# Attention scores of a hybrid layer stack: one f32 product replaced by three f32r products of split queries and keys

**Trace summary.** One profiled execution on the slowest core, in us unless ns is written; L12 is line 12 of the kernel. 1 busy time (PEld: TensorE's weight loads), 2 busy tenths in 40 slices (PEclk: granted clock), 3 DMA queues, 4 the chain that ended last, 5 costly groups with the idle time before them and its releaser, 6 DMA issues. The chain is left out here.

```text
span 2989.2 us, 36821 instructions
## 1 busy us (share of the span) xinstructions
PE 2758.0 (92%) x13163; PEld 2190.9 (73%) x13163; DVE 1586.3 (53%) x3227; ACT 1099.1 (37%) x2378; POOL 640.4 (21%) x528
## 2 busy tenths in 40 slices
PE   4799998999999799789998899996899999899999
PEld 2677887888888578678886677775787777667776
DVE  5555771555666466454444666664543331465564
ACT  2611221222222222334432555553522221366664
POOL 0004661544454200032322000000000000033332
PEclk7899999999999999899998899998899999999999
DMA  8215446444545455688886555563322223522221
GB/s 255 95 68 138 149 150 156 137 143 145 147 145 157 130 198 189 234 260 260 281 271 202 147 175 166 164 180 99 130 72 86 79 75 120 166 64 85 86 86 64
DMA packets 468474, 445.07 MB, mean 149 GB/s; under 512 B 157796, under 2 KB 366012, under 8 KB 466876
## 3 DMA queue, kind: packets, MB, share of 16 engines
q1 hardware_dynamic: 364788, 337.20, 38.2%
q10 hardware_dynamic: 103504, 105.51, 10.5%
HBM read 281.50 MB, written 162.70 MB: 149 GB/s over the span
## 5 line engine op out<-in xcount | busy, mean ns | idle before, releaser
L2842 PE MATMUL a_pg<-a_hT,a_whl 128*128 128x512 f32 x640 | 257.0, 402 | 3.4 <-DVE a_whl L878 3.4
L2843 PE MATMUL a_pg<-a_hT,a_whl 128*128 128x512 f32 x640 | 252.0, 394 | 0.0
L2844 PE MATMUL a_pg<-a_hT,a_whl 128*128 128x512 f32 x640 | 251.6, 393 | 0.0
L884 PE MATMUL p_g<-hT,w_hl 128*128 128x512 f32 x512 | 212.8, 416 | 0.0
L830 PE MATMUL pg<-hT,w_hl 128*128 128x512 f32 x512 | 206.2, 403 | 7.1 <-DVE w_hl L878 7.1
L832 PE MATMUL pg<-hT,w_hl 128*128 128x512 f32 x512 | 201.9, 394 | 0.0
L831 PE MATMUL pg<-hT,w_hl 128*128 128x512 f32 x512 | 201.7, 394 | 0.0
L886 PE MATMUL p_g<-hT,w_hl 128*128 128x512 f32 x512 | 200.8, 392 | 0.0
L885 PE MATMUL p_g<-hT,w_hl 128*128 128x512 f32 x512 | 200.3, 391 | 0.0
L2842 PEld LDWEIGHTS a_pg<-a_hT,a_whl 128*128 128x128 f32 x640 | 121.7, 190 | 42.1 <-DVE a_whl L878 11.4
L2844 PEld LDWEIGHTS a_pg<-a_hT,a_whl 128*128 128x128 f32 x640 | 121.7, 190 | 26.4
(11 more groups left out here) (521 smaller groups left out, 6848.8 us busy)
## 6 DMA issues: line engine op xcount, KB each, us to landing
s_wt<-s5w_d SPq DMA_DIRECT2D x64, 354.0 KB
w_raw<-in_ev_w_in SPq DMA_DIRECT2D x32, 512.0 KB, 5.5
s5w_d<-gate_sums SPq DMA_DIRECT2D x32, 512.0 KB, 3.0
vo_d<-e_stage ACTq DMA_DIRECT2D x64, 256.0 KB, 3.9
shared<-h_d SPq DMA_DIRECT2D x28, 512.0 KB, 4.1
arena<-in_ada_w SPq DMA_DIRECT2D x8, 1536.0 KB, 12.1
ada_w<-in_ada_w SPq DMA_DIRECT2D x32, 384.0 KB, 8.2
a_raw<-in_od_w_in SPq DMA_DIRECT2D x40, 256.0 KB, 3.5
```

The source lines that it names most:

```text
L884: nc.tensor.matmul(out, w(0, k), x(0, k), start=(k == 0), stop=False)
L2842: mm(bank, w[:, 0, k, :], x[:, 0, k, :], start=(k == 0), stop=False)
L2843: mm(bank, w[:, 0, k, :], x[:, 1, k, :], start=False, stop=False)
L2844: last = mm(bank, w[:, 1, k, :], x[:, 0, k, :], start=False, stop=(k == KC - 1))
```

**Old kernel.**

- median of 3 runs: 2992.31 us (2987.31 to 2993.15)
- profiled execution, its own time: 2991.0 us
- its span: 2989.2 us
- PE, PEld busy: 2758.0 us (92%), 2190.9 us (73%)
- DVE, ACT, POOL busy: 1586.3 (53%), 1099.1 (37%), 640.4 (21%) us
- granted clock of TensorE, mean: 0.962

**Computes.**

```python
def swa_layer(hn, positions, w_in, q_g, k_g, sinks, w_out):
    proj = hn @ w_in
    q, k, v, z = jnp.split(proj, [A_Q, A_Q + A_KV, A_Q + 2 * A_KV], axis=-1)
    q = rope_partial(rmsnorm(q.reshape(bsz, seq, A_HEADS, A_HEAD_DIM), q_g), positions)
    k = rope_partial(rmsnorm(k.reshape(bsz, seq, A_KV_HEADS, A_HEAD_DIM), k_g), positions)
    ...
    a = sliding_window_attention(q, k, v, sinks)
    return (a * jax.nn.silu(z)) @ w_out

    def block(j):          # in sliding_window_attention, one window of 128 queries
        ...
        s = jnp.einsum('bqkgd,bskd->bkgqs', qj, kj) * scale
        s = jnp.where(valid, s, -jnp.inf)
        p = jax.nn.softmax(jnp.concatenate([s, sink], axis=-1), axis=-1)[..., :-1]
        return jnp.einsum('bkgqs,bskd->bqkgd', p, vj)
```

**Modification.** The scores of a step become three products in f32r that add up in PSUM: rounded queries by rounded keys, rounded queries by the rest of the keys, the rest of the queries by rounded keys. In the projection stage ScalarE rounds each rotated query unit and VectorE forms the rest; both are stored, in q_d and ql_d, one unit later than before. The keys are split in the attention stage in five pieces, one ahead of the first scores and the others within steps 1, 9, 22 and 38. Two more query tiles are in flight, and some buffers are placed elsewhere.

```diff
--- before.py
+++ after.py
@@ -164,7 +164,7 @@
     m.cq_d = dram("cq_d", [D, SEQ])
     m.ck_d = dram("ck_d", [D, SEQ])
     m.vo_d = dram("vo_d", [NMC, P, MH, 2 * HD])
-    m.q_d = dram("q_d", [D, SEQ])
+    m.q_d, m.ql_d = dram("q_d", [D, SEQ]), dram("ql_d", [D, SEQ])
     m.k_d = dram("k_d", [AKV * AD, SEQ])
     m.v_d = dram("v_d", [SEQ, AKV * AD])
     m.z_d = dram("z_d", [D, SEQ])
...
@@ -2423,6 +2424,11 @@
         pair = [sb(f"a_pair{j}", [P, 2 * BT]) for j in range(2)]
         rst, swap = ([t[:, 0:BT], t[:, BT:2 * BT]] for t in pair)
         pick = sb("a_pick", [P, 2, P])
+        q_hi = [nc.alloc_sbuf_tensor_at(f"a_q_hi{j}", [P, BT], F32R, offset=m.gate_at + 4 * j * BT) for j in range(2)]
+        q_lo = [nc.alloc_sbuf_tensor_at(f"a_q_lo{j}", [P, BT], F32R, offset=at) for j, at in enumerate((m.rq_at, m.rinv_at))]
+        q_no = {nb: i for nb, i in rope_no.items() if KINDS[nb[0]] == "q"}
+        KS_ = len(rope_no) - len(q_no)
+        stores = lambda i: 16 * ((min(i, KS_) + 1 - i % 2) // 2 if i < KS_ else KS_ // 2) + 32 * (max(i - KS_, 0) // 2)
         qa_pair = sb("a_qa", [P, 2 * BT])
         qa = [qa_pair[:, BT * j:BT * (j + 1)] for j in range(2)]
         turn1 = sb("a_turned", [P, BT])
...
@@ -2490,9 +2497,15 @@
                     if KINDS[n] not in "qk":
                         return
                     i = rope_no[n, b]
-                    sp.wait_ge(roped, i + 1)
-                    dst = (m.q_d if KINDS[n] == "q" else m.k_d).rearrange("(i p) (b t) -> i p b t", p=P, b=NB)
-                    sp.dma_start(dst[PART[n], :, b], rst[i % 2][:]).then_inc(r_out[i % 2], 16)
+                    place = lambda d_: d_.rearrange("(i p) (b t) -> i p b t", p=P, b=NB)[PART[n], :, b]
+                    if KINDS[n] == "k":
+                        sp.wait_ge(roped, i + 1)
+                        sp.dma_start(place(m.k_d), rst[i % 2]).then_inc(r_out[i % 2], 16)
+                    else:
+                        sp.wait_ge(q_rounded, i - KS_ + 1)
+                        sp.dma_start(place(m.q_d), q_hi[i % 2][:].bitcast(F32)).then_inc(r_out[i % 2], 16)
+                        sp.wait_ge(q_rested, i - KS_ + 1)
+                        sp.dma_start(place(m.ql_d), q_lo[i % 2][:].bitcast(F32)).then_inc(r_out[i % 2], 16)
 
                 for j in range(4):
                     sp.dma_start(xt[0][j], hv[0, :, j]).then_inc(x0_in[j], 16)
@@ -2516,11 +2529,11 @@
                 for u, (n, b) in enumerate(order):
                     if n >= 2 and b == 0 and n + 2 < N:
                         weights(n + 2)
-                    if u >= 2:
-                        store(*order[u - 2])
+                    if u >= 3:
+                        store(*order[u - 3])
                     if u == SPREAD:
                         for j in range(2):
-                            sp.wait_ge(r_out[j], 16 * len(rope_no) // 2)
+                            sp.wait_ge(r_out[j], stores(len(rope_no) + j))
                         for i in range(2):
                             sp.dma_start(m.kT[:, i, P:], m.k_d[P * i:P * (i + 1)]).then_inc(k_in, 16)
                         sp.dma_start(m.gate[:], m.gate_d[1:2].broadcast_to([P, D])).then_inc(gate_in, 16)
@@ -2542,7 +2555,8 @@
                 sp.wait_ge(g_done, UNITS - 2)
                 sp.dma_start(m.vv[:, 1:], m.v_d.rearrange("(t p) c -> p t c", p=P)).then_inc(m.v_in, 16)
                 tile0 = lambda d_: d_.rearrange("(i p) (t c) -> t p i c", p=P, c=P)[0]
-                sp.dma_start(m.qt0[:], tile0(m.q_d)).then_inc(m.q_in, 16)
+                sp.dma_start(m.q_hi0[:].bitcast(F32), tile0(m.q_d)).then_inc(m.q_in, 16)
+                sp.dma_start(m.q_lo0[:].bitcast(F32), tile0(m.ql_d)).then_inc(m.q_in, 16)
                 for j in range(2):
                     sp.wait_ge(st_out[j], 16 * len([x for x, i in stage_no.items() if i <= stage_no[N - 1, 0] and i % 2 == j and KINDS[x[0]] == "z"]))
                 sp.dma_start(m.zt0[:], tile0(m.z_d)).then_inc(m.z_in, 16)
@@ -2601,6 +2615,15 @@
                             act.wait_ge(summed, i // NB)
                         nc.scalar.activation(q2[b], bank, ACT.Square).then_inc(g_read, 1)
 
+                def q_round(n, b):
+                    if KINDS[n] != "q":
+                        return
+                    i = rope_no[n, b]
+                    act.wait_ge(roped, i + 1)
+                    if i >= KS_ + 2:
+                        act.wait_ge(r_out[i % 2], stores(i))
+                    nc.scalar.copy(q_hi[i % 2][:], rst[i % 2]).then_inc(q_rounded, 1)
+
                 def v_turn(n, b):
                     if KINDS[n] != "v":
                         return
@@ -2647,6 +2670,7 @@
                         act.wait_ge(var_ready, 1)
                         nc.scalar.activation(root, var, ACT.Sqrt).then_inc(sd_ready, 1)
                     out(n, b)
+                    q_round(*order[u - 1])
                     v_turn(*order[u - 1])
                     if u == SPREAD + 1:
                         act.wait_ge(rq_turned, 1)
@@ -2749,12 +2773,23 @@
                     if i == 0:
                         v.wait_ge(tables, 1)
                     v.wait_ge(permuted[i % 2], 64 * (i // 2 + 1))
-                    if i >= 2:
-                        v.wait_ge(r_out[i % 2], 16 * (i // 2))
+                    if 2 <= i < KS_ + 2:
+                        v.wait_ge(r_out[i % 2], stores(i))
+                    if i >= KS_ + 2:
+                        v.wait_ge(q_rested, i - KS_ - 1)
                     dve.add(tt(turn1[:], swap[i % 2][:], rs_[:, ts_], ALU.mult))
                     L(tt(rst[i % 2][:], qa[i % 2], rc[:, ts_], ALU.mult))
                     tt(rst[i % 2][:], rst[i % 2][:], turn1[:], ALU.add).then_inc(roped, 1)
                     v.wait_ge(roped, i + 1)
+
+                def q_rest(n, b):
+                    if KINDS[n] != "q":
+                        return
+                    i = rope_no[n, b]
+                    v.wait_ge(q_rounded, i - KS_ + 1)
+                    if i >= KS_ + 2:
+                        v.wait_ge(r_out[i % 2], stores(i))
+                    tt(q_lo[i % 2][:], rst[i % 2], q_hi[i % 2][:].bitcast(F32), ALU.subtract).then_inc(q_rested, 1)
 
                 def scale_k(c):
                     b, i = c // 2, c % 2
@@ -2795,6 +2830,7 @@
                     if (n, b) in ((2, 1), (2, 3)):
                         angle_tables(b // 2)
                     rope(*order[u - 1])
+                    q_rest(*order[u - 2])
                     if (n, b) == (ROPED[-1] + 1, 2):
                         v.wait_ge(summed, len(ROPED))
                         v.wait_ge(roped, len(rope_no))
@@ -2802,7 +2838,8 @@
                     if (n, b) == (ROPED[-1] + 2, 1):
                         v.wait_ge(sd_ready, 1)
                         v.wait_ge(var_ready, 1)
-                        v.wait_ge(r_out[0], 16 * len(rope_no) // 2)
+                        for j in range(2):
+                            v.wait_ge(r_out[j], stores(len(rope_no) + j))
                         rsqrt_steps(nc, L, var, root, m.rinv[:], rst[0])
                         v.sem_inc(rinv_ready, 1)
                         for h in range(2):
@@ -2916,14 +2953,18 @@
     with ExitStack() as ctx:
         sb = lambda n, s, d=F32: ctx.enter_context(nc.sbuf_tensor(n, s, d))
         kT, vv, mask, first = m.kT, m.vv, m.mask, m.mask0
+        khl = [sb("b_k_hi", [P, 2, P + SEQ], F32R), nc.alloc_sbuf_tensor_at("b_k_lo", [P, 2, P + SEQ], F32R, offset=m.kT_at)]
+        q_hi = [m.q_hi0] + [nc.alloc_sbuf_tensor_at(f"b_q_hi{j}", [P, KC, P], F32R, offset=m.shared_at + 4 * (m.shared_used + j * D)) for j in range(2)]
+        q_lo = [m.q_lo0, nc.alloc_sbuf_tensor_at("b_q_lo1", [P, KC, P], F32R, offset=m.spare_at + 4 * D)]
+        pieces = (0, 2 * P, P + BT, P + 2 * BT, P + 3 * BT, P + 4 * BT)
+        SPLIT = {1: 1, 9: 2, 22: 3, 38: 4}
         rest = m.shared[:, m.shared_used:]
         cut = [rest[:, j * D:(j + 1) * D] for j in range(9)]
-        qt = [m.qt0[:]] + [x.rearrange("p (i c) -> p i c", i=KC) for x in cut[0:2]]
         zt = [m.zt0[:]] + [x.rearrange("p (i c) -> p i c", i=KC) for x in cut[2:4]]
         ht = cut[4:7]
-        sc = [x.rearrange("p (h c) -> p h c", h=4) for x in cut[7:9]] + [sb("b_sc", [P, 4, 2 * P])[:]]
+        sc = [x.rearrange("p (h c) -> p h c", h=4) for x in cut[7:9]] + [m.gate[:].rearrange("p (h c) -> p h c", h=4)]
         pT = [sb(f"b_pT{j}", [P, 2, 4, P]) for j in range(2)]
-        yf = [sb(f"b_y{j}", [P, 2, P]) for j in range(2)]
+        yf = [rest[:, 9 * D + 2 * P * j:9 * D + 2 * P * (j + 1)].rearrange("p (r c) -> p r c", r=2) for j in range(2)]
         yhl = [sb(f"b_yhl{j}", [P, 2, KC, P], F32R) for j in range(2)]
         sink = m.sink
         st = [sb(f"b_stat{j}", [P, 5, 4]) for j in range(3)]
...
@@ -2950,7 +2993,12 @@
                 def q_tile(t):
                     if t >= 3:
                         sp.wait_ge(s_done, 4 * (t - 2))
```

(59 more changed lines are left out.)

**Forecast.** It took PE to bound the attention stage: 64 steps gaining 0.14 us each, 9 us in all, less 2 us of added costs, made 7 us less, 2985 us, range 2968 to 3012.

**Outcome.** Change in run time: +3.9%.

| | before | after |
|---|---|---|
| median of 5 runs each | 2993.15 us (2987.31 to 2994.97) | 3110.05 us (3108.35 to 3111.99) |
| span of the profiled execution | 2989.2 us | 3106.1 us |
| PE busy | 2758.0 us (92%) | 2784.2 us (90%) |
| mean granted clock | 0.962 | 0.945 |

The ratio is 1.0391, with a 95% interval of 1.0380 to 1.0403: 117 us slower. The range forecast ended at 3012 us.

A forecast was written before the change was run, and what follows sets the result against it.

The forecast's parts named there:

- one more query tile to load ahead of the first scores, some 1 us: Start of the attention stage: loading an extra query tile before the first scores was to cost some 1 us.
- the overlap: Attention stage: of at most 4 us of added costs, including the extra query tile's load, 2 us may hide.
- The strongest way to the other side: Scores: loads and products of the halves cease to overlap, 1.58 us a step, 3029 us; slower in all had chance 0.26.
- shorten by 0.14 us: Attention stage, scores of each step: a gain of 0.14 us, 9 us in all over 64 steps.
- half of the 0.23 us of a 512-column product: Scores: a 256-column f32r product was estimated at 0.115 us, half of the 0.23 us for 512 columns.
- a gain of 0.18 by the products: Scores of a step: 6 pairs in 0.69 us, with 0.2 for filling and changing over 0.89, a gain of 0.18 us.
- about 1.0 us by proportion: Scores of a step: 12 weight loads were to keep PEld about 1.0 us, scaled from 0.73 us for 8.
- The cast and the subtraction of the first piece of the keys: Before the first scores of the attention stage: splitting the first piece of the keys was to take 1.3 us.
- The forecast that the new work in the projection hides: Projection stage: the added cast, subtraction and store of each query unit were to hide, with PE at nine tenths and more.
- the forecast took off 2: Attention stage: 2 us were subtracted from the 9 us gain for added costs of 4 us at most.

**Why the prediction was wrong, point by point.**

**The main cause.** The change makes every block's first scores wait for a second query tile (the rest that rounding leaves), and puts that tile's load in SyncE's program behind the store of an earlier output. SyncE works in order, so the load is issued only when that output has been added and stored, and it lands 7.0 us too late, for 13 of 16 blocks: 90.5 us of TensorE standing. With the load moved ahead of the store, where it follows the other two loads of its round, and nothing else different, the kernel takes 2987.24 us instead of 3110.05. With the load and its wait added alone to the kernel before, it takes 3111.43 us instead of 2990.52.

**Why this load and not the old one.** The old query tile stands at the same place of the loop, but it has three buffers and is the one of block t+3 when the output of block t-1 is stored; the late issue leaves it a block of some 23 us. The new one has two buffers and is the one of block t+2. By the program's order VectorE completes the output of block t-1 at the end of step 4t+7, and the scores of block t+2 are due at the start of step 4t+8. In the trace of the changed kernel the store was issued at 2788.49 us and TensorE stood from 2789.78, 1.3 us later; the load was issued 3.0 us behind the store and landed 5.2 us after that. 8.2 less 1.3 is 6.9 us, the stall. Blocks 0 to 2 are loaded before any store is waited for, which is why there are 13 stalls and not 16. Two buffers are enough: the kernel with the early load has two as well.

**The clock.** Behind each stall the granted clock is 0.50, the lower of its two levels (1.2 and 2.4 GHz), and PE's products come at half rate. The low clock lasts between 3.4 and 6.4 us behind one stall, and 63.4 us behind all 13 together, added up from windows of 10 us in which PE is busy throughout. At half rate, half of that is lost, 31.7 us. The spans of the changed kernel and of the one with the early load agree with this: they differ by 121.7 us (3106.1 and 2984.4), of which 90.5 us are stalls and 31.2 remain, 2.4 us a stall. With the load alone on the old kernel the same difference is 120.4 less 89.5, 30.9 us. The Trainium skill, "TensorE: Matmul & The Clock Gate", section "HAM oscillation — how this bites in real kernels", describes a matmul kernel in which each tile's wait for a DMA lets the clock fall, so that every tile starts slow. The traces here agree: 0.50 behind the stalls, 1.00 throughout 2700 to 2950 us once they are gone.

**What failed in the prediction.** It forecast 2985 us, 7 less than before. It named the extra query tile only once, as "one more query tile to load ahead of the first scores, some 1 us". The step that failed is the overlap: it followed the load for block 0, took the other fifteen as hidden without giving a reason, and never asked what SyncE waits for ahead of the issue. In its place the runs showed 13 stalls, 90.5 us, and the low clock behind them, 31.2 us. Both the place in the loop and the wait are in the diff. The trace of before had the delay as well: in its attention stage SyncE waits 306.5 us for the adds of outputs and 31.0 us for stores to land. The error is a missing term of 120 us, not a wrong size.

**The strongest way to the other side** was put to weight loads and products that cease to overlap, at 3029 us. That did not happen: with the early load the 12 products hold PE for 0.92 us a step. The result was slower for another reason.

**What was right, and what only looked so.** A step's scores were forecast to shorten by 0.14 us, and they shortened by 0.15 (1.07 to 0.92 us in the kernel with the early load). The pairs of products follow each other every 0.12 us, as half of the 0.23 us of a 512-column product suggested. The 0.14 itself is in part luck: it was chosen between a gain of 0.18 by the products and a smaller one by 12 weight loads, put at "about 1.0 us by proportion". The proportion gives 1.10 (0.73 times 12, by 8), which leaves no gain at all; the 12 loads then held PEld for 0.78 us (2805.42 to 2806.20), so they were no bound. The cast and the subtraction of the first piece of the keys were put at 1.3 us together and took 0.62 and 0.69; the first scores start 2.1 us later (2594.5 against 2592.4 us). The forecast that the new work in the projection hides held: PE is at 100.00 of 100 us from 2200 to 2300 before and after.

**What was too small even without the stalls.** With the early load, the stage from the first scores to the last shrank by 6.8 us (364.4 to 357.6), where 63 steps times 0.15 would be 9.5. Some 3 us were lost on the way, and with the later start of 2.1 us that is near 5 us where the forecast took off 2. The windows put the loss in the first steps: from 2600 to 2700 us PE is busy 89.35 us at a clock of 0.93 with the early load, 91.14 at 0.96 before. How much is the clock and how much the split's later pieces, no run tells apart. Without the stalls the change is worth 3.3 us by the medians (2990.52 to 2987.24, ratio 0.9989), where 7 were forecast; the interval, 0.9978 to 1.0000, hardly excludes no gain.

**What to carry to other kernels.**

When a change adds a load, find its place in the issuing engine's program and write down every wait in front of it; then compare the step at which the last of them clears, plus the landing time, with the step that needs the data. A buffer that is free early does not help if the instruction that fills it stands behind a store that comes late. A stall costs more than its length: here 7.0 us of standing cost another 2.4 at the lower clock.

**What the runs showed of the hardware.**

- Two f32r products of 64 rows and 256 columns, on the two halves of the rows, start together: a row for both is 0.28 us long, as one record is. They follow the pair before by 0.12 us, each with its own load of 128 columns of weights (PEld records of 0.19 us). 12 load and product pairs fit in 0.92 us with the change to the next kind of work; the 8 records of four f32 products took 1.07.
- With four loads of 512 KB issued one behind the other, the place in the order goes with the time to landing: the same tile took 5.0 to 5.2 us as the second of them and 7.2 to 7.4 as the last.
- Behind stalls of 4.0 us (3.7 to 4.4) the granted clock was 0.50 as it was behind those of 7.0. With the load issued right behind the store and ahead of the residual tile, the windows of one stall are (length; busy time and instructions of PE, PEld, DVE, ACT, POOL; clock; DMA share; GB/s):

```profile
2780.50:2784.50 4.00, 0.29 (x6) 0.08 (x2) 1.10 (x4) 0.95 (x4) 1.89 (x1) 0.86 1.03 300
2784.50:2787.50 3.00, 3.00 (x19) 2.78 (x20) 1.36 (x5) 0.00 (x0) 0.00 (x0) 0.50 1.07 329
2787.50:2790.50 3.00, 3.00 (x10) 2.46 (x9) 0.83 (x6) 2.46 (x9) 0.00 (x0) 0.55 0.40 119
2790.50:2793.50 3.00, 3.00 (x24) 1.93 (x24) 0.42 (x1) 0.79 (x5) 0.00 (x0) 1.00 0.00 0
```

  The shorter stall saved 3.0 us of standing but little of the low clock: the span of 3069.3 us is 84.9 over that of the kernel with the early load, of which 52.0 are stalls, so 32.9 remain, 2.5 us a stall. The low clock lasted 58.4 us behind its 13 stalls, against 63.4 behind the longer ones.
